# A two-layer backbone step on eight cores: query block split, fewer filler matmuls, padded weight rows, part of the table made on chip

## The diff under test

- The fourth query block of each layer was computed whole, with transposes and key scores, ahead of the product of item 5; now half of it comes ahead of item 7, half ahead of item 8, the transposes ahead of item 9, the scores ahead of item 11. In layer 0 the first modulation block beside the items moves from items 6 and 10 to 9 and 12.
- The filler matmuls ahead of the products of the last six items go from 3, 2, 2, 2, 1, 0 to 2, 1, 1, 1, 0, 0.
- Each weight row of 16 KB is followed by 4 KB of padding in memory; the padding isn't read.
- The table that is loaded after the first pieces has 825 columns instead of 1,791; GpSimd and VectorE write the full tables into SBUF from it.

```diff
+PITCH = PIECE + D
...
-TABLE_EARLY = TABLE["pair"][0]
+TABLE_EARLY = TABLE["cos"][0]
+WIDE = {}
+_t = 0
+for _name, _n in (("pair", P), ("cos", 3 * HD), ("sin", 3 * HD), ("shift", 2 * P), ("kmask", TOPK), ("band", 2 * ROWS),
+                  ("near_band", ROWS), ("near_head", 4), ("of_eight", GROUP), ("send", P), ("quarter", 4 * ROWS)):
+    WIDE[_name] = (_t, _n)
+    _t += _n
+WIDE_W = _t
...
-FOURTH_AT = 5
+FOURTH_AT = {"query": 7, "turn": 9, "scores": 11}
-BESIDE = [{("m1.0", 0): 6, ("m1.0", 1): 10, ("m1.1", 0): 15, ("m1.1", 1): 19, ("m0.5", 0): 24, ("m0.5", 1): 28,
+BESIDE = [{("m1.0", 0): 9, ("m1.0", 1): 12, ("m1.1", 0): 15, ("m1.1", 1): 19, ("m0.5", 0): 24, ("m0.5", 1): 28,
            ("m1.2", 0): 47},
           {("m1.5", 0): 14, ("m1.5", 1): 18}]
-CLOCK_AT = {APART - 4: 3, APART - 3: 2, APART - 2: 2, APART - 1: 2, APART: 1}
+CLOCK_AT = {APART - 4: 2, APART - 3: 1, APART - 2: 1, APART - 1: 1}
...
-                dst, src = piece_buffer(n), w_kv if n == PIECE0["kv"] else weights[n - (n > PIECE0["kv"]), :, :]
+                dst, src = piece_buffer(n), w_kv if n == PIECE0["kv"] else weights[n - (n > PIECE0["kv"]), :, 0:PIECE]
...
+            of_cos, of_sin = (tab(name, 6, HD // 4) for name in ("cos", "sin"))
+            to_cos, to_sin = (MADE[:, WIDE[name][0]:WIDE[name][0] + 3 * HD].rearrange("p (a b c) -> p a b c", b=2, c=HD // 4) for name in ("cos", "sin"))
+            pool.tensor_copy(to_cos[:, :, 0, :], of_cos).then_inc(sem("turns_made"), 1)
+            pool.tensor_copy(to_cos[:, :, 1, :], of_cos).then_inc(sem("turns_made"), 1)
...
+            pool.tensor_tensor(PAIR.rearrange("p (a b) -> p a b", a=2), IDENT[:, 0:ROWS].unsqueeze(1).to_broadcast([P, 2, ROWS]),
+                               IDENT[:, ROWS:P].unsqueeze(1).to_broadcast([P, 2, ROWS]), ALU.add).then_inc(sem("pair_made"), 1)
+            pool.tensor_tensor(QUARTER, tab("quarter").unsqueeze(1).to_broadcast([P, 4, ROWS]),
+                               tab("of_quarter").unsqueeze(2).to_broadcast([P, 4, ROWS]), ALU.mult).then_inc(sem("wide_made"), 1)
...
+            pool.wait_ge(sem("pair_made"), 1)
+            pool.tensor_copy(EXPAND[:, 0:FULL * P].rearrange("p (a b) -> p a b", b=TOPK),
+                             PAIR[:, 0:OWN].unsqueeze(2).to_broadcast([P, OWN, TOPK])).then_inc(sem("expanded"), 1)
...
+            pe.wait_ge(sem("pair_made"), 1)
+            pe.wait_ge(sem("wide_made"), 4)
...
-                    if at == FOURTH_AT:
-                        queries(3)
+                    if FOURTH_AT["query"] <= at < FOURTH_AT["query"] + 2:
+                        k0 = KH * (at - FOURTH_AT["query"])
+                        queries(3, range(k0, k0 + KH))
+                    if at == FOURTH_AT["turn"]:
                         turn_queries(3)
+                    if at == FOURTH_AT["scores"]:
                         key_scores(3)
...
-                    if at == FOURTH_AT:
+                    if at == FOURTH_AT["turn"]:
                         queries(3)
+                    if at == FOURTH_AT["turn"] + 1:
                         turn_queries(3)
+                    if at == FOURTH_AT["scores"] + 1:
                         key_scores(3)
...
+            eight = IDENT.rearrange("p (a b) -> p a b", b=TOPK)
+            own.mark(V.tensor_reduce(KMASK, IDENT.rearrange("p (a b) -> p b a", b=TOPK), AX.X, ALU.add))
+            own.mark(V.tensor_reduce(OF_EIGHT, eight, AX.X, ALU.add))
+            own.mark(V.tensor_scalar(BAND, IDENT, 0.0, None, ALU.mult))
+            own.do(V.tensor_scalar(NEAR_BAND, IDENT[:, 0:ROWS], 0.0, None, ALU.mult))
+            V.tensor_copy(BAND[:, ROWS - GROUP:ROWS], OF_EIGHT).then_inc(sem("bands_made"), 1)
+            V.tensor_reduce(NEAR_BAND[:, OWN:OWN + NEAR], OF_EIGHT.rearrange("p (a b) -> p b a", b=NEAR), AX.X, ALU.add).then_inc(sem("bands_made"), 1)
+            own.do(V.tensor_reduce(NEAR_HEAD, OF_EIGHT.rearrange("p (a b) -> p a b", b=NEAR), AX.X, ALU.add))
...
+            dve.wait_ge(sem("turns_made"), 4)
...
-        "weights": np.stack(stream), "w_kv": columns(w_in[:, q_w:q_w + kv_w]),
+        "weights": np.pad(np.stack(stream), ((0, 0), (0, 0), (0, PITCH - PIECE))), "w_kv": columns(w_in[:, q_w:q_w + kv_w]),
```

More of the change, by code:

```diff
@@ L157 @@
 _t = 0
-for _name, _n in (("ident", P), ("row_kind", 2 * ROWS), ("pair", P), ("cos", 3 * HD), ("sin", 3 * HD), ("mask", 2),
+for _name, _n in (("ident", P), ("row_kind", 2 * ROWS), ("cos", 3 * HD // 2), ("sin", 3 * HD // 2), ("mask", 2),
                   ("token_kind", 2 * WINDOW), ("pool", 4 * ROWS),
-                  ("shift", 2 * P), ("kmask", TOPK), ("band", 2 * ROWS), ("near_band", ROWS), ("near_head", 4),
-                  ("send", P), ("group", GROUPS),
+                  ("shift", 2 * ROWS), ("of_half", 2), ("send", GROUP), ("group", GROUPS),
                   ("iota", TOPK), ("rowat", TOPK),
-                  ("quarter", 4 * ROWS)):
+                  ("quarter", ROWS), ("of_quarter", 4)):
     TABLE[_name] = (_t, _n)
@@ L223, in build_step @@
         TAB = sb("TAB", [P, TABLE_W])
+        MADE = sb("MADE", [P, WIDE_W])
         PAR = sb("PAR", [2 * NVEC, HALF])
@@ L267, in tab, with wide @@
             return view(TAB, at, *(dims or (n,)))
-        IDENT, PAIR, QUARTER = tab("ident"), tab("pair"), tab("quarter", 4, ROWS)
-        COS, SIN, MASKS = tab("cos", 3, HD), tab("sin", 3, HD), tab("mask")
+        def wide(name, *dims):
+            at, n = WIDE[name]
+            return view(MADE, at, *(dims or (n,)))
+        IDENT, PAIR, QUARTER = tab("ident"), wide("pair"), wide("quarter", 4, ROWS)
+        COS, SIN, MASKS = wide("cos", 3, HD), wide("sin", 3, HD), tab("mask")
         ROW_KIND, TOKEN_KIND = tab("row_kind", 2, ROWS), tab("token_kind", 2, WINDOW)
[L272 to L275, removed]
+        POOLA, SHIFT = tab("pool", 4, ROWS), wide("shift", 2, P)
+        KMASK, BAND, IOTA, ROWAT = wide("kmask"), wide("band"), tab("iota"), tab("rowat")
+        NEAR_BAND, NEAR_HEAD = wide("near_band"), wide("near_head")
+        SEND, OF_GROUP, OF_EIGHT = wide("send"), tab("group"), wide("of_eight")
         XA = view(AREA_A, 0, TILES, D)
@@ L396, in _ @@
             pool.wait_ge(sem("table_rest"), 16)
[L397 to L405, removed]
             pool.wait_ge(sem("hf_act"), KC // 2)
@@ new lines, in _ @@
+            pool.tensor_scalar(to_sin[:, :, 0, :], of_sin, -1.0, None, ALU.mult).then_inc(sem("turns_made"), 1)
+            pool.tensor_copy(to_sin[:, :, 1, :], of_sin).then_inc(sem("turns_made"), 1)
+            for kind, k0, n in ((1, 0, NSAMPLE), (0, NSAMPLE, NPROMPT), (1, NALL, PAST)):
+                pool.tensor_copy(MASK[:, k0:k0 + n], MASKS[:, kind:kind + 1].to_broadcast([P, n])).then_inc(sem("mask_made"), 1)
+            pool.tensor_tensor(PAIR.rearrange("p (a b) -> p a b", a=2), IDENT[:, 0:ROWS].unsqueeze(1).to_broadcast([P, 2, ROWS]),
+                               IDENT[:, ROWS:P].unsqueeze(1).to_broadcast([P, 2, ROWS]), ALU.add).then_inc(sem("pair_made"), 1)
@@ new lines, in _ @@
+            pool.tensor_tensor(QUARTER, tab("quarter").unsqueeze(1).to_broadcast([P, 4, ROWS]),
+                               tab("of_quarter").unsqueeze(2).to_broadcast([P, 4, ROWS]), ALU.mult).then_inc(sem("wide_made"), 1)
+            for j in range(2):
+                pool.tensor_tensor(SHIFT[:, j, :].rearrange("p (a b) -> p a b", a=2), tab("shift", 2, ROWS)[:, j:j + 1, :].to_broadcast([P, 2, ROWS]),
+                                   tab("of_half").unsqueeze(2).to_broadcast([P, 2, ROWS]), ALU.mult).then_inc(sem("wide_made"), 1)
@@ new lines, in _ @@
+            pool.tensor_copy(SEND.rearrange("p (a b) -> p a b", b=TOPK), tab("send").unsqueeze(2).to_broadcast([P, GROUP, TOPK]))\
+                .then_inc(sem("wide_made"), 1)
+            pool.wait_ge(sem("pair_made"), 1)
+            pool.tensor_copy(EXPAND[:, 0:FULL * P].rearrange("p (a b) -> p a b", b=TOPK),
+                             PAIR[:, 0:OWN].unsqueeze(2).to_broadcast([P, OWN, TOPK])).then_inc(sem("expanded"), 1)
+            for e in range(4):
+                at = FULL * P + 2 * TOPK * e
+                pool.tensor_copy(EXPAND[:, at:at + 2 * TOPK].rearrange("p (a b) -> p a b", b=TOPK),
+                                 PAIR[:, OWN:OWN + NEAR].unsqueeze(2).to_broadcast([P, NEAR, TOPK])).then_inc(sem("expanded"), 1)
@@ L603, in _ @@
             ins.then_inc(sem("q_turned"), 1)
-            pe.wait_ge(sem("table_rest"), 16)
             pe.wait_ge(sem("pool_copied"), 1)
@@ L883, in _ @@
             A.activation(ZT, PS[:, ROW_BANK, 0:256].rearrange("p (a b) -> p a b", a=4), ACT.Copy).then_inc(sem("pool_diff_copied"), 1)
-            act.wait_ge(sem("table_rest"), 16)
+            act.wait_ge(sem("bands_made"), 2)
             act.wait_ge(sem("max_made"), 1)
@@ L1080, in _ @@
                 ins.then_inc(sem("hf_dve"), 1)
-            dve.wait_ge(sem("table_rest"), 16)
+            eight = IDENT.rearrange("p (a b) -> p a b", b=TOPK)
[6 more added lines that the diff above has]
```

(29 more changed lines are left out.)

## The program it belongs to

```python
def peer(h, wq, subkeys, U, V):                       # after each of the two layers
    def one(xb):
        q = (xb @ wq).reshape(PEER_BLOCK, PEER_HEADS, 2, PEER_DK)
        s = jnp.einsum("nhpk,pek->nhpe", q, subkeys)
        sv, si = lax.top_k(s, PEER_TOPK)              # 16 of 128 keys, twice
        ...                                           # 16 of their 256 sums: fv, idx
        g = jax.nn.softmax(fv.astype(jnp.float32), axis=-1).astype(xb.dtype)
        act = jax.nn.gelu(jnp.einsum("nhed,nd->nhe", U[idx], xb), approximate=False)
        return jnp.einsum("nhe,nhed->nd", g * act, V[idx])
...
for l in range(DEPTH):                                # DEPTH = 2, d_model = 1024, 384 tokens
    mp, ms = ...                                      # silu(cond) @ mod_w[l] + mod_b[l], 6 parts
    ...                                               # l = 0: attention and pooling, l = 1: short convolution
    xp = xp + mp[5] * peer(hp, peer_wq[l], peer_subkeys[l], peer_u[l], peer_v[l])
```

## Where the time went without the edit

| what | value |
|---|---|
| time, median of 3 runs | 622.41 us (621.84 to 624.02) |
| the profiled execution's own time | 619.6 us |
| its span on core 7, the slowest (cores: 608.4 to 617.8) | 617.8 us |
| TensorE busy, share of the span | 75% |
| VectorE, ScalarE, GpSimd busy | 41%, 26%, 19% |
| moved by DMA | 200.45 MB, mean 324 GB/s |
| packets' time: gather queue, weight queue (share of 16 engines' span) | 49.9%, 45.6% |
| chain that ended last: DMA, TensorE, VectorE, ScalarE | 40%, 39%, 10%, 6% |

### Its profile

One profiled execution on the slowest core, in us unless ns is written; L12 is line 12 of the kernel. 1 busy time (PEld: TensorE's weight loads), 2 busy tenths in 40 slices (PEclk: granted clock), 3 DMA queues, 4 the chain that ended last, 5 costly groups with the idle time before them and its releaser, 6 DMA issues.

```text
span 617.8 us, 5356 instructions; the slowest of 8 cores (608.4 to 617.8 us)
## 1 busy us (share of the span) xinstructions
PE 460.6 (75%) x1869; PEld 155.9 (25%) x1869; DVE 252.7 (41%) x760; ACT 162.5 (26%) x435; POOL 114.8 (19%) x119
## 2 busy tenths in 40 slices
PE   0989989876786478677368999668778578766695
PEld 0537443443131012111001233224333212111121
DVE  1220531264742455463333322011676466663442
ACT  4121241032331322321223220101332432422232
POOL 0012000003223212322122000000124323433330
PEclk9988778786687657666555689875767756755569
DMA  8999999999999998999999999999999799999990
GB/s 273 344 331 337 341 343 342 337 343 341 333 334 337 342 343 295 320 341 341 335 343 342 329 346 330 344 344 336 327 316 317 263 333 327 332 326 339 348 354 29
DMA packets 22973, 200.45 MB, mean 324 GB/s; under 512 B 2714, under 2 KB 3322, under 8 KB 4898
## 3 DMA queue, kind: packets, MB, share of 16 engines
q0 software_dynamic: 14416, 102.77, 49.9%
q1 hardware_dynamic: 8064, 97.06, 45.6%
q10 hardware_dynamic: 466, 0.27, 0.2%
HBM read 199.78 MB, written 0.31 MB: 324 GB/s over the span
## 4 chain that ended last, share of the span: by engine, by line
DMA 40%; PE 39%; DVE 10%; ACT 6%; issue 3%; SPq 1%; POOL 0%; DVEq 0%; ACTq 0%
DMA GBUF<-peer_uv,IDX 29%; PE PS L480 10%; PE PS L796 9%; DMA GBUF<-weights 6%; DMA RINGB<-weights 5%; PE PS L686 4%; DVE GBUF L1302 3%; PE PS L573 2%; PE PS L516 2%; PE PS L738 2%; PE PS L456 2%; PE PS L591 1%; PE PS L716 1%; ACT AREA_D L967 1%; PE PS L730 1%
## 5 line engine op out<-in xcount | busy, mean ns | idle before, releaser
L796 PE MATMUL PS<-GBUF,AREA_D 128*64 128x512 f32 x392 | 154.4, 898 | 97.7 <-ACT AREA_D L967 97.4
L429 POOL DMA_INDIRECT GBUF<-peer_uv,IDX x94 | 100.6, 1071 | 426.3 <-PE PS L796 216.5
L1302 DVE CUSTOM_DVE_ANT_0 GBUF<-GBUF,AREA_A 128x1024 f32<-128x1024 f32 x64 | 77.9, 1224 | 90.3 <-DMA GBUF<-peer_uv,IDX 90.1
L796 PEld LDWEIGHTS PS<-GBUF,AREA_D 128*64 128x64 f32 x392 | 27.8, 178 | 208.8 <-ACT AREA_D L967 186.5
L965 ACT ACTIVATE GEL<-DOT 128x1 f32<-128x1 f32 x98 | 19.7, 201 | 211.4 <-DVE DOT L1302 211.4
L480 PE MATMUL PS<-RINGB,CONDX 128*64 128x512 f32 x176 | 58.8, 828 | 0.1
L967 ACT ACTIVATE AREA_D<-TAB,GEL 128x64 f32<-128x64 f32 x98 | 34.1, 348 | 3.2
L1302 DVE CUSTOM_DVE_ANT_0 GBUF<-GBUF,AREA_B 128x1024 f32<-128x1024 f32 x16 | 19.6, 1227 | 34.1 <-DMA GBUF<-peer_uv,IDX 33.8
L1302 DVE CUSTOM_DVE_ANT_0 GBUF<-GBUF,AREA_C 128x1024 f32<-128x1024 f32 x16 | 19.5, 1225 | 26.4 <-DMA GBUF<-peer_uv,IDX 26.2
L966 ACT ACTIVATE GEL<-GEL,GATE 128x1 f32<-128x1 f32 x96 | 28.3, 294 | 3.1
L480 PE MATMUL PS<-RINGB,HT 128*64 128x512 f32 x96 | 23.9, 648 | 4.9 <-DMA RINGB<-weights 4.2
(11 more groups left out here) (206 smaller groups left out, 475.5 us busy)
## 6 DMA issues: line engine op xcount, KB each, us to landing
RINGB<-weights SPq DMA_DIRECT2D x27, 2048.0 KB, 31.2
GBUF<-weights SPq DMA_DIRECT2D x14, 2048.0 KB, 26.4
AREA_A<-weights SPq DMA_DIRECT2D x3, 2048.0 KB, 18.0
AREA_A<-x_all SPq DMA_DIRECT2D x3, 512.0 KB, 7.0
GBUF<-peer_uv,IDX POOLq DMA_INDIRECT x94, 14.2
RINGB<-w_kv SPq DMA_DIRECT2D x1, 1024.0 KB, 36.7
TAB<-table SPq DMA_DIRECT2D x1, 895.5 KB, 33.1
WPOOL<-w_pool SPq DMA_DIRECT2D x1, 256.0 KB, 32.4
```

Source lines behind the costliest of these rows:

```text
L429: pool.indirect_dma_start(out=GBUF[:, i % GATHERS, :], out_offset=None, in_=peer_uv, in_offset=bass.IndirectOffsetOnAxis(ap=rows, axis=0))\
L796: ins = T.matmul(half_rows(ACC_BANK, half), WM[:, i % GATHERS, :], GBUF[:, i % GATHERS, c0:c0 + HALF], start=at == 0, stop=i == mine[-1], ...
L1302: V.tensor_tensor_reduce(out=rows, in0=rows, in1=XB[g][:, 0, :], scale=1.0, scalar=0.0, op0=ALU.mult, op1=ALU.add, accum_out=DOT[:, i % GA ...
```

## On the chip

Run time went down by 1.4%.

| | before | changed |
|---|---|---|
| time, median of 4 runs | 623.21 us (621.84 to 624.23) | 613.89 us (613.24 to 616.3) |
| ratio to before, 95% interval | | 0.9859 (0.9822 to 0.9895) |
| the profiled execution's own time | 619.6 us | 613.24 us |
| spans of the eight cores | 608.4 to 617.8 us | 608.9 to 611.4 us |

The kernel is 9.3 us faster by the medians, 1.4%. Timed on a second occasion, beside runs of the kernel before on the same chip, the changed kernel took 613.9 us against 624.94, ratio 0.9834 (0.9782 to 0.9885).

The account below looks back on a forecast made before the run. DMA engines bound most of the span, TensorE the very end. Fillers 4, table 1.5 and query block 1 sum to 6.5 us off 622.4, 615.9 us; predicted 616 us, range 611.5 to 620.

Parts of the forecast that it names:

- fillers (4): End of the kernel, TensorE: ten fillers become five, removing 5.8 us from its order; counted as 4 us off.
- the table's bytes (1.5): Table load: 895.5 KB become 412.5 KB, at 339 GB/s 1.5 us less DMA work.
- the moved query block (1): Layer 1, item 5: the block cost 2.2 us of DMA work; moved later and cut in two, it gives back 1 us.
- nothing for the padding: Weight loads: weights already move at the same rate as everything else with the engines' share at 1.00; counted 0.
- both of its reasons for the difference: End of the kernel: last products wait for the last weights and bytes, and the clock may rise an item later; hence 4, not 5.8 us.
- Its bound for the end of the last products: End of the kernel, this core: last products can't end before about 605.5 us, waiting for the last weights and bytes.
- The strongest way to slower: End of the kernel: with half the fillers the clock stays low, products end at 612.5 us, time 624.5 us; slower 0.06.

## Afterwards

### Why the prediction was right, and where its terms were off

I forecast 616 us, 6.5 us faster, from fillers (4), the table's bytes (1.5), the moved query block (1) and nothing for the padding. Measured: 613.9 us, 9.3 us faster.

**Main cause: the fillers, 3.8 of the 9.3 us.** Ten fillers, matmuls whose result nobody reads, became five beside the last six products, where TensorE sets the end. Halving them alone in the kernel before took it from 618.43 to 614.63 us. Putting the ten back into the changed kernel left a ratio of 0.9908 to before instead of 0.9834 to 0.9859. The gathers of the last two items are issued in halves; in the traces the stretch from the first such issue to the end of the last product is 22.0 us with ten fillers and 18.0 with five, medians of eight cores; over all the kernels run, five with five fillers gave 17.6 to 18.0 us and four with ten 21.8 to 22.5 us. The forecast of 4 us, out of 5.8 us of matmuls removed, was right, and both of its reasons for the difference are seen. The last two products now start when their bytes have landed, after a wait of 0.3 to 1.4 us on seven of the eight cores of the changed kernel (on two of eight in its second profile). And on some cores the clock rose later: the first product behind the slow fillers took 1.26, 1.58 and 1.95 us on three of them instead of 1.08. Its bound for the end of the last products, 605.5 us, should have been 605.9: weights made at 603.9 us, and 1.94 us of products.

**The clock did not fall.** The strongest way to slower was that five fillers would not raise the clock. In the changed kernel, on core 0, TensorE had matmuls in a row from the product of the final row at 588.9 us on; the first two fillers ran at a granted clock of 0.50 (3.73 us for two), then it was 1.00 and the products took 1.08 us, as with ten. By the second product behind those fillers the high clock was there on all eight cores. In a second profile two cores were granted 0.81 there (products of 1.28 us), which also occurs with ten fillers. The price of that way was also added up wrongly: a product at the low clock takes 1.98 us and not 1.8, and an end that is 1.7 us later on 622.4, less the table's 1.5, is 622.6 and not 624.5 us.

**The table: right in size.** 483 KB less at 339 GB/s were counted at 1.5 us; with the small table alone the kernel took 2.15 us less than before, between 0 and 3.7 us by the interval, so the size agrees but is not shown to better than that.

**The padding: the term that was mis-sized.** The prediction said that the weights already moved at the rate of everything else with the engines' share at 1.00, and counted 0. The padding alone gave 2.8 us, between 0 and 3.2 by the interval, and taking it out of the change left 613.05 us on a chip where a kernel with it (and with the query block put back) took 609.34. Both point the same way, but neither alone shows the padding: the first interval reaches no gain, and the second pair would also come from a split that costs time. The prediction was right that the padded transfers are no faster (2.96 against 2.95 us of 16 engines' time per MB); it left out the gathers beside them, which took 2.98 instead of 3.02 us per MB. The engines were busy all the time either way, at 334.5 GB/s with packed rows and 337 to 337.5 with padded ones from 170 to 231 us. A DMA share of 1.00 says that the engines always have a packet, not how long a packet takes. Why gathers gain when the weights' rows are spaced out in memory stays open. The Trainium skill, DMA: Bandwidth & Descriptors, section "Latency and other measured facts", tells of copies at row pitches from 512 KiB to 8 MiB that slow down as the pitch grows, and of 4 KiB of padding that restored the full rate at 4 MiB. Here the pitch was 16 KB and the padded rows' own packets got no faster, so that effect is not what these traces show.

**The query block: the hole was real, its worth was not seen.** The fourth query block, computed whole ahead of item 5 of layer 1, kept the DMA engines short of work for 2.2 us on core 7, and I counted 1 us for splitting it. Five kernels with the whole block all have such a hole on some core (lowest DMA share of a 3 us window 0.29 to 0.71), four with the split block have none (0.91 or more). As a mean over the cores that is about 0.6 us of DMA work. But with the block put back whole in the change, the kernel kept a ratio of 0.9833, level with the whole change. An effect of 1 us is below what the intervals of about half a per cent resolve, and so is a small cost; the direct comparison of the two on one chip was not run.

**The sum.** 4 + 1.5 + 1 + 0 is short of the measured 9.3 by about the padding's 2.8 us. That the slow core 7 of the kernel before (617.8 us, next 612.6) is not there in the profile of the change is in part chance: in 18 runs of the kernel before the slowest core was on average 3.1 us above the median core, against 6.4 us in that one profile. In the changed kernel it was 2.0 us on one occasion and 1.6 on the other. The other kernels with the whole query block have 3.1 to 3.8 us and those with the split one 2.6 and 2.7, but the change with the block put back whole has 1.65, so the split is not shown to be what brings the cores together; this stays open.

### What to carry to other kernels

Filler matmuls that hold the clock up lie in an engine's order like any other: where that engine sets the end, count each at its own length, keep as many as carry the clock through the last useful product, and stop cutting when that product starts to wait for its data (fewer than five were not tried here). When the DMA engines are full everywhere, look at the time per MB of every queue, not only of the one that a change touches: the gain can appear in its neighbour. And undo a part in the whole as well as doing it alone, on one chip with the whole: here the fillers' share came out alike both ways (0.8% alone, 0.5 to 0.7% in the whole), while the padding's and the table's rest on intervals that just reach no gain.

### What the runs showed of the hardware

TensorE's granted clock between 100 and 120 us mostly comes in pairs of cores. Windows of the table-alone kernel on cores 0 and 3:

```profile
100.00:120.00 20.00, 17.91 (x181) 7.19 (x178) 5.23 (x11) 2.59 (x5) 0.00 (x0) 0.81 1.01 340
```

```profile
100.00:120.00 20.00, 13.38 (x164) 7.36 (x154) 3.59 (x8) 1.75 (x4) 0.00 (x0) 1.00 1.00 335
```

Cores 0, 1, 4 and 5 had 0.81, cores 2, 3, 6 and 7 had 0.91 to 1.00, with the same work. In the kernel before all eight had 0.81, in the first profile of the change none; in that of the padding alone four were near 0.81. With the ten fillers put back into the change one pair was apart (core 4 at 0.83, core 5 at 1.00). The Trainium skill, TensorE: Matmul & The Clock Gate, section "Seeing it yourself", tells of a limiter that takes a whole die to 13/16 of the clock, which is 0.81, once three of its cores run dense matmuls; here the value is the same, but two pairs of one die stood apart, so the measurement decides.

The early clock is not where the time came from. From 60 to 133 us the granted clock, mean of the cores, was 0.77 in the kernel before and 0.92 in the changed one. The first gather went out at 139.23 us in the kernel before (core 7) and at 133.46 us in the changed one (core 0), and its dot product started at 153.74 and at 149.28 us. The second gather went out at 140.68 and 134.96 us, and its dot product started at the same time in both, by the chain of waits, before and after:

```profile
140.68 17.16 DMA GBUF<-peer_uv,IDX
...
158.00 1.23 DVE GBUF L1302
```

```profile
134.96 22.92 DMA GBUF<-peer_uv,IDX
158.04 1.23 DVE GBUF L1343
```

With the DMA engines full (share 1.00) the second gather took 22.9 us instead of 17.2, so the 6 us that TensorE gained early were given back there. Over the eight cores the first gather's dot product came 6 us earlier (median), the second's 0.8 us.
